# Scale sums by quarters, weight splits placed between TensorE's answers, and a reordered program end in a float32 transformer and expert kernel

**Profiler page.** One profiled execution on the slowest core, in us unless ns is written; L12 is line 12 of the kernel. 1 busy time (PEld: TensorE's weight loads), 2 busy tenths in 40 slices (PEclk: granted clock), 3 DMA queues, 4 the chain that ended last, 5 costly groups with the idle time before them and its releaser, 6 DMA issues.

```text
span 1445.3 us, 18193 instructions
## 1 busy us (share of the span) xinstructions
PE 1324.1 (92%) x6691; PEld 1090.8 (75%) x6691; DVE 1014.2 (70%) x1608; ACT 746.4 (52%) x927; POOL 157.7 (11%) x263
## 2 busy tenths in 40 slices
PE   6999788999999988879999998998769999999994
PEld 5876577888878866767888876786568788888883
DVE  5967576655565765676555558787568898989894
ACT  5654544443435356445434343483427676767672
POOL 0741201000000435020000000410200000000000
PEclk9999899999999979899999999999969999999997
DMA  8451133665565300335665644445549798989870
GB/s 275 170 175 59 59 117 117 204 194 183 191 181 164 110 1 2 111 118 167 197 194 178 202 155 156 145 148 178 230 146 356 284 361 320 364 314 362 317 289 29
DMA packets 122644, 271.83 MB, mean 188 GB/s; under 512 B 15158, under 2 KB 68556, under 8 KB 107980
## 3 DMA queue, kind: packets, MB, share of 16 engines
q1 hardware_dynamic: 122440, 270.84, 55.3%
q10 hardware_dynamic: 132, 0.03, 0.0%
HBM read 269.80 MB, written 1.05 MB: 187 GB/s over the span
## 4 chain that ended last, share of the span: by engine, by line
PE 78%; DVE 14%; ACT 4%; issue 2%; POOL 1%; DMA 0%; SPq 0%; DVEq 0%; ACTq 0%
PE bank L2231 22%; PE bank L2233 22%; PE bank L2232 22%; DVE t_wlo L1354 3%; PE bank L2710 1%; PE bank L2332 1%; ACT t_whi L882 1%; PE bank L2347 1%; PE bank L2305 1%; PE bank L2322 1%; PE bank L2296 1%; DVE t_wlo L1365 1%; DVE t_z L2015 1%; PE bank L2413 1%; PE bank L2770 1%
## 5 line engine op out<-in xcount | busy, mean ns | idle before, releaser
L1354 DVE TENSOR_TENSOR t_wlo<-t_raw,t_whi 128x2048 fp32r<-128x2048 f32 (+3 forms) x144 | 319.8, 2231 | 136.2 <-ACT t_whi L882 135.1
L2231 PE MATMUL bank<-t_whi,t_ahi 128*128 128x512 f32 (+3 forms) x808 | 321.5, 398 | 29.1 <-DVE t_wlo L1354 8.1
L2231 PE MATMUL bank<-t_whi,t_bhi 128*128 128x512 f32 (+1 forms) x800 | 311.9, 390 | 13.6 <-DVE t_shared L1658 5.0
L2232 PE MATMUL bank<-t_wlo,t_ahi 128*128 128x512 f32 (+3 forms) x808 | 316.1, 391 | 0.0
L2233 PE MATMUL bank<-t_whi,t_alo 128*128 128x512 f32 (+3 forms) x808 | 316.1, 391 | 0.0
L882 ACT ACTIVATE t_whi<-t_raw 128x2048 fp32r<-128x2048 f32 (+3 forms) x144 | 263.9, 1843 | 91.5 <-PE bank L2233 87.0
L2233 PE MATMUL bank<-t_whi,t_blo 128*128 128x512 f32 (+1 forms) x800 | 305.9, 382 | 0.0
L2232 PE MATMUL bank<-t_wlo,t_bhi 128*128 128x512 f32 (+1 forms) x800 | 305.4, 382 | 0.0
L2231 PEld LDWEIGHTS bank<-t_whi,t_ahi 128*128 128x128 f32 x808 | 155.1, 192 | 65.0 <-issue 20.3
L2231 PEld LDWEIGHTS bank<-t_whi,t_bhi 128*128 128x128 f32 x800 | 150.9, 189 | 45.0 <-DVE t_shared L1658 5.1
L2233 PEld LDWEIGHTS bank<-t_whi,t_alo 128*128 128x128 f32 x808 | 154.7, 192 | 31.4
(11 more groups left out here) (392 smaller groups left out, 1393.5 us busy)
## 6 DMA issues: line engine op xcount, KB each, us to landing
t_raw<-in_ffn_w_in SPq DMA_DIRECT2D x88, 512.0 KB, 4.7
t_raw<-in_ffn_w_out SPq DMA_DIRECT2D x22, 1024.0 KB, 4.9
t_raw<-in_w_in SPq DMA_DIRECT2D x18, 1024.0 KB, 5.2
t_raw<-in_exp_w_up SPq DMA_DIRECT2D x18, 1024.0 KB, 7.1
t_raw<-in_exp_w_gate SPq DMA_DIRECT2D x15, 1024.0 KB, 7.1
t_raw<-in_exp_w_down SPq DMA_DIRECT2D x15, 1024.0 KB, 6.8
t_memo<-in_exp_w_down SPq DMA_DIRECT2D x14, 1024.0 KB, 6.3
t_feat<-in_exp_w_gate SPq DMA_DIRECT2D x12, 1024.0 KB, 5.1
```

The costliest lines, as they stand in the source:

```text
L1354: dve.tensor_tensor(wlo[slot][:, 0:n], raw[slot][:, 0:n], whi[slot][:, 0:n].bitcast(F32), ALU.subtract).then_inc(lo_done, 1)
L2231: pe.matmul(dst, lhi, rhi_, start=start, stop=False)
L2232: pe.matmul(dst, lhi, rlo_, start=False, stop=False)
```

**Old kernel.**

| what | us |
|---|---|
| median of three runs | 1439.63 (1438.88 to 1442.25) |
| the profiled execution | 1447.05, span 1445.3 |
| TensorE matmul busy | 1324.1 (92% of the span) |
| VectorE busy | 1014.2 (70%) |
| ScalarE busy | 746.4 (52%) |
| GpSimd busy | 157.7 (11%) |
| TensorE on the chain that ended last | 78% of the span |
| VectorE and ScalarE on that chain | 14% and 4% |

**Computes.**

```python
def rms_norm(x, gain):
    return x * lax.rsqrt(jnp.mean(x * x, axis=-1, keepdims=True) + 1e-6) * gain

def memory_cross_attention(h, m, w_q, w_kv, w_o, q_norm, k_norm):
    q = rms_norm((h @ w_q).reshape(B, S, 4, 128), q_norm)
    k, v = ...                     # of m, k normed in the same way
    s = einsum('bshd,bmhd->bhsm', q, k) * 128 ** -0.5
    return einsum('bhsm,bmhd->bshd', softmax(s), v).reshape(B, S, 512) @ w_o

def hier_moe(h, ...):              # one group of 4, its best 2 experts
    for e in range(16):
        he = silu(xt @ e_gate[e]) * (xt @ e_up[e])
        y = y + comb[:, e:e + 1] * (he @ e_down[e])

# second block
x = x + (g_a * y_a + g_b * y_b) @ w_out[l]
x = x + hier_moe(rms_norm(x, norm2_g[l]), ...)
return rms_norm(x, norm_f_g)
```

**Patch.**

- Rows' reciprocal roots take fewer operations: the shift of the bits and the halving are folded into one multiply-add.
- The sums of squares ahead of the router and at the program's end are made in quarters (512 columns of 128 tokens), as each part of x is ready, and the router's root is begun between the turned copies.
- Memory attention: the scales of heads 2 and 3 go from VectorE to GpSimd (17 small operations, their sums by ScalarE), the first item's probabilities are scaled by VectorE, and splits are moved.
- Splits of weight units in the attention loops are placed at other steps, one of them in halves.
- Router: the first expert's low part comes one step later; the first slot weights and the first tanh come ahead of further splits.
- The choice of overflow experts goes from VectorE to GpSimd.
- Program end: the last hidden rows are copied before the last two splits finish, the last unit is multiplied half by half, and copies, scatter, adds, squares, the last gain and the stores go by halves; ScalarE and GpSimd do the first 128 tokens' last products.

```diff
             def rsqrt(n, d, first=0):
-                step(dve.tensor_scalar(m, m, 1.0 / d, EPS, ALU.mult, ALU.add))
-                step(dve.tensor_scalar(s_bits[:, first:first + n], m.bitcast(I32), 1, None, ALU.logical_shift_right))
-                step(dve.tensor_scalar(y.bitcast(I32), s_bits[:, first:first + n], -1.0, 1597463007.0, ALU.mult, ALU.add))
-                dve.tensor_scalar(m, m, -0.5, None, ALU.mult)
+                step(dve.tensor_scalar(m, m, -0.5 / d, -0.5 * EPS, ALU.mult, ALU.add))
+                step(dve.tensor_scalar(y.bitcast(I32), m.bitcast(I32), -0.5, SEED, ALU.mult, ALU.add))
...
+            def mem_q_scales(l):            # on GpSimd
+                by_token = lambda v: v.rearrange("p (c h) -> p c h", c=C)
+                pool.wait_ge(flag("heads_squared"), HEADS_SQUARED.index(f"memq{l}b") + 1)
+                step(pool.tensor_tensor(by_token(q_sum), by_token(q_sum), half_scale2[:, :].unsqueeze(2).broadcast_to([P, C, 2]), ALU.mult))
+                step(pool.tensor_scalar(q_sum, q_sum, -0.5 / P, -0.5 * EPS, ALU.mult, ALU.add))
+                step(pool.tensor_scalar(q_y.bitcast(I32), q_sum.bitcast(I32), -0.5, SEED, ALU.mult, ALU.add))
+                for _ in range(3):
+                    step(pool.tensor_tensor(q_t, q_y, q_y, ALU.mult))
+                    step(pool.tensor_tensor(q_u, q_t, q_sum, ALU.mult))
+                    step(pool.tensor_scalar(q_u, q_u, 1.5, None, ALU.add))
+                    step(pool.tensor_tensor(q_y, q_y, q_u, ALU.mult))
+                pool.tensor_tensor(mem_q_scale[:, :, 2:4], ...).then_inc(flag("mem_q_scaled"), 1)
...
-            scale_probs(items_mem(0), L[0]["mheads"])
+            mem_q_scales(0)
+            scale_probs(items_mem(0), L[0]["mheads"], 1)
...
             def mem_attention(l, run, second_turn, banks, first_out):      # on VectorE
+                        if t == 2:
+                            weigh(1)
+                            dve.wait_ge(flag("mem_q_scaled"), l + 1)
...
                     if t == 1:
-                        mem_q_norm(l, 1)
-                    if t == 4:
-                        split_to(first_out)
+                        weigh(0)
+                        for m in range(2):
+                            pm = run.prob[0][:, T * m:T * m + T]
+                            ins = dve.tensor_tensor(pm, pm, item_inv[:, m:m + 1].broadcast_to([P, T]), ALU.mult)
+                        ins.then_inc(prob_scaled, 1)
+                    if 3 <= t < 5:
+                        weigh(t - 1)
...
+                    if t == 5:
+                        split_to(first_out)
...
-                        if t == 18:                 # VectorE, first attention
-                            split_to(kv[3].end + 1)
+                        if t == 8:
+                            half_lo(0)
+                        if t == 16:
+                            half_lo(1)
...
-            product(N["out"][1:2], None)            # ScalarE, ahead of the router
+            for n in range(2):
+                for c in range(C):
+                    act.wait_ge(slab_dve, N["out"][n].done_dve - 1 + c)
+                    ins = act.activation(part, x[:, c, 512 * n:512 * n + 512], ACT.Square, accum_out=sumsq[:, 2 * n + c:2 * n + c + 1])
+            ins.then_inc(flag("rows_squared"), 1)
             to_t(N["h2turn"], range(2, 4), gain_of(G_N2), ahi)
-            act.wait_ge(slab_dve, N["out"][-1].done_dve)
-            squares(x, "moe")
...
-            expert_lo(E.base)                       # VectorE, router
             dve.wait_ge(flag("counted"), 1)
...
-            expert_lo(E.base + 1)
+            expert_lo(E.base)
...
+            expert_lo(E.base + 1)
+            group_rows(0, (0,))
             expert_lo(E.base + 2)
-            group_rows(0)
+            group_rows(0, (1,))
...
-                        if n == 1:                  # ScalarE, experts
-                            expert_tanh(0)
...
                         if n == 0:
                             slot_weights(0)
+                            expert_hi(E.up(1))
+                            expert_tanh(0)
...
                     if n:
                         expert_hi(E.down(n - 1))
+                        expert_hidden(n - 1)
                         if n < N_RUN:
-                            expert_hidden(n - 1)
                             expert_tanh(n)
                         ...
                         expert_hi(E.down(n - 1) + 1)
-                expert_hidden(N_RUN - 1)
-                group_out(N_GRP)
+                act.wait_ge(flag("first_half_out"), 1)
+                act.activation(YHI[:, 0:512], y_bank(N_GRP, 0)[:, :], ACT.Copy).then_inc(y_hi, 1)
+                act.wait_ge(unit_used, E.down(N_RUN - 1) + 2)
+                act.activation(YHI[:, 512:D], y_bank(N_GRP, 1)[:, :], ACT.Copy).then_inc(y_hi, 1)
...
-                        if n == 4:                  # VectorE, experts
-                            choose_over()
...
                     if n:
                         expert_lo(E.down(n - 1))
+                        expert_hidden(n - 1)
                         if n < N_RUN:
-                            expert_hidden(n - 1)
                             expert_half(n)
...
-                expert_hidden(N_RUN - 1)
...
                     expert_up(n, TB[0], E.up(n))    # TensorE
                 if n:
                     expert_turn(n - 1)
+                else:
+                    slot_weights(0)
...
-                for c in range(C):                  # SyncE
-                    sp.wait_ge(flag("out_ready"), c + 1)
-                    sp.dma_start(out[0, P * c:P * c + P, :], XN[:, c, :]).then_inc(flag("stored"), 16)
+                for c in range(C):
+                    for n in range(2):
+                        sp.wait_ge(flag(f"out_ready{c}"), n + 1)
+                        sp.dma_start(out[0, P * c:P * c + P, 512 * n:512 * n + 512], XN[:, c, 512 * n:512 * n + 512]).then_inc(flag("stored"), 16)
```

More of the change, by code:

```diff
@@ L284, in build @@
         mem_scale = sb("mem_scale", [P, C])
+        q_sum, q_y, q_t, q_u = (sb(n, [P, 2 * C])[:, :] for n in ("q_sum", "q_y", "q_t", "q_u"))
         s_bits = sb("s_bits", [P, 64], I32)
@@ L756, in _, with scale_probs @@
             ins.then_inc(flag("masks_ready"), 1)
-            def scale_probs(items, run):
+            def mem_q_scales(l):
[9 more added lines that the diff above has]
+                    step(pool.tensor_tensor(q_y, q_y, q_u, ALU.mult))
+                pool.tensor_tensor(mem_q_scale[:, :, 2:4], by_token(q_y), half_scale[:, :].unsqueeze(2).broadcast_to([P, C, 2]),
+                                   ALU.mult).then_inc(flag("mem_q_scaled"), 1)
+            def scale_probs(items, run, first=0):
                 for t, it in enumerate(items):
+                    if t < first:
+                        continue
                     p_ = run.prob[(run.first + t) % 4]
@@ L868, in _, with add_up @@
                 for m in range(PER_GRP):
-                    ins = pool.memset(turn_to[:, j, m:m + 1], float((m + 1 + j) % PER_GRP))
-            ins.then_inc(flag("moe_prepared"), 1)
+                    pool.memset(turn_to[:, j, m:m + 1], float((m + 1 + j) % PER_GRP))
+            for g in range(N_GRP):
+                ins = pool.memset(first_of[:, g:g + 1], float(PER_GRP * g))
+            step(ins)
+            pool.memset(over_g, 0.0).then_inc(flag("moe_prepared"), 1)
+            def add_up(out_, parts):
+                step(pool.tensor_tensor(out_, parts[0], parts[1], ALU.add))
+                for part in parts[2:]:
+                    step(pool.tensor_tensor(out_, out_, part, ALU.add))
@@ new lines, in _ @@
+            pool.wait_ge(flag("token_weights"), 1)
+            step(pool.tensor_scalar(rank[:, 1, :], rank[:, 0, :], -float(P), None, ALU.add))
+            step(pool.tensor_scalar(is_big, totals, float(P), None, ALU.is_gt))
+            add_up(is_big[:, 0:1], [is_big[:, g:g + 1] for g in range(1, N_GRP)])
+            step(pool.tensor_scalar(is_big[:, 0:1], is_big[:, 0:1], -1.0, 1.0, ALU.mult, ALU.add))
+            step(pool.tensor_tensor(least_big, least.rearrange("p (g i) -> p g i", g=N_GRP),
+                                    is_big.unsqueeze(2).broadcast_to([P, N_GRP, PER_GRP]), ALU.mult))
@@ new lines, in _ @@
+            add_up(least_i, [least_big[:, g, :] for g in range(N_GRP)])
+            step(pool.tensor_tensor(turned_to, turn_to, least_i.unsqueeze(1).broadcast_to([P, N_OVER, PER_GRP]), ALU.mult))
+            add_up(over_i, [turned_to[:, :, m] for m in range(PER_GRP)])
+            step(pool.tensor_tensor(first_of, first_of, is_big, ALU.mult))
+            add_up(over_g, [first_of[:, g:g + 1] for g in range(N_GRP)])
+            step(pool.tensor_tensor(over_i, over_i, over_g.broadcast_to([P, N_OVER]), ALU.add))
@@ new lines, in _ @@
+            for m in range(1, PER_GRP):
+                step(pool.tensor_tensor(turned_w, weights8[:, :, m + 1:m + 1 + N_OVER],
```

(103 more changed lines are left out.)

98 lines of the change are left out of this document (57 added, 41 removed).

**After the run.** New time over old: 0.9738, so faster.

| | us |
|---|---|
| before, median of 4 runs of this comparison | 1440.94 |
| changed, median of 4 runs | 1403.26 (1401.5 to 1405.25) |
| ratio | 0.9738, 95% interval 0.9713 to 0.9763 |
| changed, second comparison on another chip | 0.9770, 0.9755 to 0.9785 (1407.97 against 1441.79) |
| spans of the two profiled executions | 1445.3 and 1400.0 |

The account below looks back on a forecast made before the run. TensorE carried 78% of the chain that ended last, nearly all of it staying; gains where the chain leaves TensorE summed to 21.5 us, taking 1439.63 us to 1418 us, between 1408 and 1429.

Parts of the forecast that it names:

- the sum: Whole kernel: all forecast gains added, 21.5 us against 1439.63 us, giving 1418 us.
- The moved splits of the attention loops: Moved splits, counted together with shorter roots: 2.5 us gained for both.
- the shorter roots: Reciprocal roots with fewer operations, counted together with moved splits: 2.5 us gained for both.
- the overflow choice: Choice of overflow experts: moving it relieves VectorE, not the chain; 0.5 us gained.
- the 2.5 us of the router: Router: a split leaves the front of a count already there, and squares leave the path ahead of it; 2.5 us.
- the early copy of the last hidden rows: Program end: low part copied ahead of the last unit's split lets the first 12 matmuls run during it; 4.5 us.
- the work by halves: Program end: copies hide under matmuls, squares shorten, three engines share the last products; about 4.5 us less.
- The first expert's tanh ahead of splits: First expert pass: weights and tanh ahead of splits, where TensorE is idle for about 5 us; 4 us gained.
- The memory attention: Head scales as 17 small GpSimd operations, each under its product's 399 ns; 1.5 us per layer, 3 us in all.

**Why the prediction was wrong.**

The direction was right, and the range was missed: 1403.26 us against 1418 with 1408 to 1429. The main cause of the outcome is the order of work in ScalarE's and VectorE's streams: TensorE no longer stands idle for splits of weights at four places (behind both attention loops, at the first expert pass, ahead of the last down product) and behind the choice of overflow experts, and, which the forecast left out, it no longer runs at half clock (1.2 GHz in place of 2.4) behind most of them. With the old orders put back, the expert stage lost 12.1 us in three waits and 5.6 us in slow matmuls, and the attention loops 6.0 and 2.8 us.

Two steps failed. The first is how the sum prices a wait: it counted its duration alone. At a granted clock of 0.50 to 0.63, 9 to 12 matmuls start in the 4 us behind a wait, where 17 to 20 start at 1.00. Filling four of the waits with unread matmuls, and shortening none, made the kernel before 6.5 us faster (ratio 0.9955, 0.9939 to 0.9971) and kept the clock at 1.00 there. The trace before had shown it, ahead of the wait at the first expert pass and behind it (start us, us, what):

```profile
1074.76 0.23 PE bank L2233
...
1080.32 0.80 PE bank L2231
1081.12 0.43 PE bank L2232
```

The second is the size of two terms of idle time. The moved splits of the attention loops stood in the sum with the shorter roots at 2.5 us and removed waits of 6.2; the overflow choice stood at 0.5 us and removed one of 2.9. Over the whole span TensorE's idle time fell by 24.1 us between the two profiles, near the 21.5 of the sum, but that nearness is luck: those terms were too small, and the 2.5 us of the router did not come. The rest of the 45.3 us between the two spans is the same 6691 matmuls in 1302.9 us and not 1324.1, at a granted clock of 0.981 and not 0.962. Some 11 of these 21.2 us stand in the stretches with the removed waits; the profiled execution of the kernel before was also its slowest, and by the medians the change is worth 34 to 38 us.

Point by point:

- The program's end, forecast 4.5 us for the early copy of the last hidden rows and 4.5 us for the work by halves: the stretch from the last turn to the end went from 29.6 to 20.6 us, 9.0 (4.9 and 4.1 us, split at the last down matmul). The numbers are right. The first is so in part by luck: TensorE's idle time there fell by 3.4 us only, from 5.2 to 1.2 and 0.65, and the other 1.5 us are matmuls that no longer run at half clock. The halves were read from the trace and not run alone.
- The first expert's tanh ahead of splits, forecast 4 us: the 5.0 us wait is gone, and with it the slow matmuls behind. With these orders put back the trace lost 4.5 us at the wait and 2.8 us behind it. Right mechanism, size 7.3 and not 4.
- The overflow choice, forecast as 0.5 us since it would relieve VectorE and not the chain: wrong. 20 small operations ahead of two splits had made TensorE wait 2.9 us at 1140 us; put back, 3.0 us of wait and 1.4 us of slow matmuls came. The table of waits before had that line; the forecast took VectorE's average load for the answer and did not place the wait.
- The moved splits of the attention loops, forecast at 2.5 us together with all shorter roots: 7 to 12 us when put back alone, 8.8 of them at the two waits by the trace. The table of waits before had them in one line of five waits, 8.6 us in all and the longest 3.3. This is the term that was undersized most.

```profile
PE bank L2231 <- DVE t_wlo L1354: 8.6, 5, 3.3
```

- The memory attention, forecast 3 us: 4 to 9 us by time when put back, about 5 by its trace. GpSimd's small operations, which are 16 and not 17 by the edit and the trace, took mostly 0.2 us each (203.03 to 207.83 us in all), half of the 0.4 us product that was taken as their bound.
- The router, forecast 2.5 us of gain: its stretch became 1.6 us longer. The split that left the path did help (1.0 us less between the two counts of experts), but the sum of the quarters and the root's first step now meet two products of GpSimd, and took 1.29 and 2.57 us. With them put behind the turned copies the stretch was 2.8 us shorter and the kernel took 1402.5 us against 1408.0 on the same chip. Even then it was 13.8 us from the last addition to x to the count, and 14.0 before the change: the squares in quarters gained next to nothing there. The forecast took durations from a place where GpSimd was idle.

What stays open: stretches of half clock in the first 22 us and in the first attention loop came and went between executions. Two kernels that are the same up to 211 us were 3.7 us apart there, and no run here settles what decides it. Some of the 45.3 us between the spans is of this kind, about 1.6 us of it in the first 22. The end by halves and the shorter roots were read from traces, and not run alone.

**What to carry to other kernels.**

Price a wait of TensorE twice: its own length, and the matmuls behind it that may run at half clock, some 1.4 to 2.8 us each here; look at the granted clock right behind it before setting the price, since the same wait was followed by half clock in some executions and not in others. Where an engine makes operands for TensorE from one in-order stream, look up each wait of TensorE by name and place and ask what stands ahead of the producer, even if it is only twenty small operations. When small operations of VectorE are moved earlier, look at what GpSimd runs at that moment.

**What the runs showed of the hardware.**

An operation of VectorE on 128x2 in SBUF took 1.29 and 2.57 us while GpSimd ran products on 128x512, and 0.17 to 0.23 us without; VectorE's copies from PSUM beside the same products kept their 0.4 us. GpSimd pays too: its overflow choice shows operations on a few elements at 0.2 us and, between them, others at over 2 us, which end within 0.1 us of a split that VectorE ran. GpSimd, then VectorE's splits:

```profile
1042.65 0.23 POOL L913 TENSOR_SCALAR t_z<-t_z 128x2 f32<-128x2 f32 x1 [27.57 <-DVE t_z L2315]
1042.96 2.11 POOL L914 TENSOR_SCALAR t_z<-t_z 128x4 f32<-128x4 f32 x1
1045.15 0.20 POOL L908 TENSOR_TENSOR t_z<-t_z 128x1 f32<-128x1 f32 x1
...
1045.99 2.14 POOL L917 TENSOR_TENSOR t_z<-t_z 128x16 f32<-128x16 f32 x1
```

```profile
1042.68 2.30 DVE L1473 TENSOR_TENSOR t_wlo<-t_feat,t_whi 128x2048 fp32r<-128x2048 f32 x1
1045.76 2.29 DVE L1473 TENSOR_TENSOR t_wlo<-t_raw,t_whi 128x2048 fp32r<-128x2048 f32 x1 [0.77 <-ACT t_whi L967]
```

The Trainium skill, "SBUF — State Buffer", section "Terms", says that VectorE and GpSimd share one pair of ports, which one instruction holds for its whole length while the loser is blocked. The trace agrees in the 2.11 us of an operation on 128x4, which ended with VectorE's split. It goes further than one instruction, though: VectorE's 2.57 us operation began as the second of GpSimd's two products did, and ended only with the memsets that stand behind that product of 2 us.

Half clock was not seen behind every wait. Behind the 1.2 and 0.65 us in which TensorE stood at 1380 and 1384 us in the changed kernel, the matmuls went on 0.23 us apart. Nor does the length of a wait alone decide. Behind the overflow choice TensorE stood idle for 2.9 to 3.0 us in three traces. In the kernel before, the 4 us behind that wait had a clock of 1.00 (first row, 19 matmuls started); with the orders of the expert stage put back in the changed kernel they had 0.59 (second row, 11), and with the other four waits of the kernel before filled, 0.57:

```profile
1143.30:1147.30 4.00, 4.00 (x19) 3.40 (x20) 4.00 (x2) 0.90 (x1) 0.00 (x0) 1.00 0.76 242
1118.40:1122.40 4.00, 4.00 (x11) 3.19 (x12) 4.00 (x2) 0.00 (x0) 0.00 (x0) 0.59 0.78 252
```
